# Cached sample scores of the index block: sixteen single units become eight pairs in two PSUM banks

## The edit

A list PAIRS_BEHIND names eight steps, and behind each of them two units are placed, an upper and a lower one. Behind steps 5 to 8, 11, 14, 17 and 20 there is none. The upper score goes to bank 7 and the lower to bank 4, and PE issues the two matmuls one after the other, without a wait between them. Ahead of a pair's scores stand the two sums of the pair before it. The two sums of the last pair follow step 20. The first unit gets a wait for zidx_copied of all nine tiles, because bank 4 held the projections until then. ACT's relu reads the bank that belongs to its unit; the list units_last goes away (it was empty).

```diff
+PAIRS_BEHIND = [9, 10, 12, 13, 15, 16, 18, 19]
...
-    units_behind, u = {n: [] for n in range(len(steps))}, 0
-    for n in range(5, len(steps)):
-        units_behind[n] = [u]
-        u += 1
-    units_last = list(range(u, len(UNITS)))
+    units_behind = {n: [] for n in range(len(steps))}
+    for p, n in enumerate(PAIRS_BEHIND):
+        units_behind[n] = [2 * p, 2 * p + 1]
...
                 if u == 0:
                     pe.wait_ge(s_qb, 1)
+                    pe.wait_ge(s_zi, NT)
                     pe.wait_ge(s_kit, layer * (16 * 2 * NPG) + 16 * 2 * NPG)
-                else:
+                elif rr_ == 0:
                     pe.wait_ge(s_zr, u)
                 part = slice(64 * rr_, 64 * rr_ + 64)
-                pe.matmul(bank(7), QB[part, g, :], kitc[part, g, 512 * a:512 * a + 512],
+                pe.matmul(bank((7, 4)[rr_]), QB[part, g, :], kitc[part, g, 512 * a:512 * a + 512],
                           start=True, stop=True).then_inc(s_zs, 1)
...
             def sample(u):
+                if u % 2:
+                    return
                 if u:
+                    sample_sum(u - 2)
                     sample_sum(u - 1)
                 sample_score(u)
+                sample_score(u + 1)
...
-            for u in units_last:
-                sample(u)
+            sample_sum(len(UNITS) - 2)
             sample_sum(len(UNITS) - 1)
...
-                act.activation(rs[:, u // 2 % 2, 512 * rr_:512 * rr_ + 512], bank(7), ACT.Relu).then_inc(s_zr, 1)
+                act.activation(rs[:, u // 2 % 2, 512 * rr_:512 * rr_ + 512], bank((7, 4)[rr_]), ACT.Relu
+                               ).then_inc(s_zr, 1)
```

## What the kernel has to compute

```python
def index_scores(qi, ki, wi):
    dots = jnp.einsum('bthd,bsd->bths', qi, ki)          # 8 heads of 32 channels
    return jnp.einsum('bth,bths->bts', wi, jax.nn.relu(dots))
```

```python
ki_past = cache_kidx[layer, page_table].reshape(DB, past, IDX_DIM)
ki_all = jnp.concatenate([ki_past, ki], axis=1)
score = index_scores(qi, ki_all, wi)                     # then top_k(score, 256)
```

## Where the time went without the edit

| What | Value |
|---|---|
| Median of 3 runs | 4019.4 us (4018.82 to 4027.4) |
| The profiled execution | 4021.43 us, its span 4019.6 us |
| PE busy | 3682.7 us (92%) |
| DVE busy | 2140.9 us (53%) |
| ACT busy | 1030.8 us (26%) |
| POOL busy | 1162.7 us (29%) |
| Mean granted TensorE clock | 0.937 of full speed |
| Index block, layer 0, step 9 to its end | 98.5 to 139.0 us of the span |

### Its profile

One profiled execution on the slowest core, in us unless ns is written; L12 is line 12 of the kernel. 1 busy time (PEld: TensorE's weight loads), 2 busy tenths in 40 slices (PEclk: granted clock), 3 DMA queues, 4 the chain that ended last, 5 costly groups with the idle time before them and its releaser, 6 DMA issues. The chain is left out here.

```text
span 4019.6 us, 51182 instructions
## 1 busy us (share of the span) xinstructions
PE 3682.7 (92%) x19290; PEld 2740.2 (68%) x19290; DVE 2140.9 (53%) x4297; ACT 1030.8 (26%) x2084; POOL 1162.7 (29%) x1039
## 2 busy tenths in 40 slices
PE   6999988899989999999799998888999799999996
PEld 4454664466658999999655446644766589999995
DVE  5999555553255333333669995554524543333335
ACT  3301233541222112221241112244412221212112
POOL 3014673312032122221330266533111322211213
PEclk9999957999999999999999998579999899999998
DMA  4111003541212111111021010044421121111101
GB/s 149 48 45 48 6 1 130 192 150 53 74 43 84 42 42 42 42 50 44 0 102 42 32 44 6 2 173 169 129 80 47 54 73 42 47 57 42 42 31 44
DMA packets 143028, 255.04 MB, mean 63 GB/s; under 512 B 24577, under 2 KB 76162, under 8 KB 142594
## 3 DMA queue, kind: packets, MB, share of 16 engines
q1 hardware_dynamic: 130562, 215.00, 15.7%
q0 software_dynamic: 12288, 37.76, 2.7%
HBM read 231.31 MB, written 21.42 MB: 63 GB/s over the span
## 5 line engine op out<-in xcount | busy, mean ns | idle before, releaser
L2560 PE MATMUL ps<-ffn_parts 128*128 128x384 f32 (+1 forms) x4608 | 777.9, 329 | 22.3 <-POOL ffn_parts L2652 22.3
L2560 PEld LDWEIGHTS ps<-ffn_parts 128*128 128x128 f32 x4608 | 773.4, 189 | 25.7 <-POOL ffn_parts L2652 23.2
L2577 PE MATMUL ps<-ffn_parts 128*128 128x512 f32 x3072 | 713.0, 391 | 5.9 <-DVE arena L2711 5.9
L2577 PEld LDWEIGHTS ps<-ffn_parts 128*128 128x128 f32 x3072 | 572.1, 188 | 137.7 <-DVE arena L2711 21.9
L2711 DVE TENSOR_TENSOR arena<-arena,ps 128x1024 f32<-128x1024 f32 x288 | 351.6, 1221 | 311.7 <-PE ps L2577 289.8
L922 PE MATMUL ps<-arena,arena_w 128*128 128x384 f32 (+1 forms) x1152 | 359.9, 476 | 3.6 <-PEq L454 2.6
L2657 POOL TENSOR_TENSOR ffn_parts<-arena,ffn_parts 128x1024 fp32r<-128x1024 f32 x64 | 153.9, 2405 | 579.3 <-ACT ffn_parts L2611 579.3
L931 PE MATMUL ps<-arena_w,arena 128*128 128x512 f32 (+3 forms) x864 | 318.6, 526 | 2.4 <-ACT mix_rest L1107 2.4
L922 PEld LDWEIGHTS ps<-arena,arena_w 128*128 128x128 f32 x1152 | 222.3, 194 | 141.0 <-issue 11.4
L328 DVE TENSOR_SCALAR_CACHE_REDUCE mix_rest<-mix_rest,small 128x384 bf16<-128x384 f32 (+4 forms) x330 | 278.8, 875 | 2.1
L2704 DVE TENSOR_TENSOR arena<-arena 128x384 f32<-128x384 f32 (+1 forms) x96 | 77.8, 836 | 360.9 <-ACT arena L2630 360.9
(11 more groups left out here) (328 smaller groups left out, 5279.4 us busy)
## 6 DMA issues: line engine op xcount, KB each, us to landing
arena<-in_w_down SPq DMA_DIRECT2D x32, 1024.0 KB, 7.6
arena_w<-in_w_in SPq DMA_DIRECT2D x10, 2048.0 KB, 8.4
arena_w<-in_kv SPq DMA_DIRECT2D x64, 256.0 KB
mix_rest<-in_kv SPq DMA_DIRECT2D x64, 256.0 KB
ffn_raw<-in_w_up SPq DMA_DIRECT2D x16, 1024.0 KB
arena<-in_w_up SPq DMA_DIRECT2D x16, 1024.0 KB, 5.9
out_y_prompt<-arena SPq DMA_DIRECT2D x3, 4096.0 KB, 15.6
arena<-out_y_prompt SPq DMA_DIRECT2D x2, 4096.0 KB, 14.0
```

Of the source, the lines that this page charges most:

```text
L2560: ins = pe.matmul(bank(3 * c + b, y - x), w[:, k, :], h[:, k, x:y], start=(k == 0 and h is HH and w is WH), stop=(k == KC - 1 and w is WL))
L2577: ins = pe.matmul(bank(b0 + a), u[:, c, tcol(t)], d[:, c, 512 * a:512 * a + 512], start=(c == 0 and u is UH and d is DH), stop=(c == FFC - ...
```

## On the chip

New time over old: 1.0024, so close to no change.

| | before | changed |
|---|---|---|
| Median | 4020.78 us (18 runs, 4010.93 to 4030.22) | 4032.07 us (18 runs, 4020.42 to 4038.07) |
| Ratio to before, 95% interval | | 1.0024 (1.0014 to 1.0033), 9.7 us (5.6 to 13.3) |
| The profiled execution, its span | 4021.43 us, 4019.6 us | 4033.61 us, 4031.8 us |
| Mean granted clock of TensorE | 0.937 | 0.932 |

The change made the kernel slower by about a quarter of a percent. Single executions of one kernel lie 10 to 20 us apart, so the ratios, which pair runs made side by side, are what kernels are compared by here.

A forecast was written before the change was run, and what follows sets the result against it. PE was taken to bound the kernel. Over both layers, 4.0 us of later block ends (waits less lead) plus 7.3 us of slow clock made 11.3 us on a median of 4019.4: 4030.7 us, range 4020 to 4038.

The forecast's parts named there:

- What bounds the kernel: From step 9 to the block's end PE sets the pace, busy 38.80 of 40.50 us, DVE 33.95.
- The pair at 1.06 us: Two unit scores in a row, 2.10 us on PE, become one pair of 1.06, eight times in each layer.
- The rival in which pairs don't overlap: Pairs take 2.10 us, so PE has 8.3 us more in each layer: 4040 us, chance 0.04.
- The lead at step 9, 4.6 us: With no units behind steps 5 to 8, score 9 starts at 94.6 instead of 99.19 us.
- The waits from step 9 on, 6.7 us: New PE waits for relus: 1.8 us behind step 11, 2.15 each behind 14 and 17, 0.6 between 9 and 10.
- The work from step 9 on: Scores 9 to 20: 14 sums and 8 pairs, 22.5 us, replace 11 sums and 11 unit scores, 22.6 us.
- The clock of the long stretch, 1.1 us: Half clock after PE's waits between 84.4 and 90.1 us costs 1.1 us in each layer, between 0.5 and 1.7.
- The clock of the gaps, 2.55 us: Behind steps 11, 14 and 17, one gap in two loses the clock at 1.7 us each: 2.55 per layer.
- Score 20 to the mixer block, 6.35 us: Behind score 20 the chain of relu, adds and mask stays as before; the block ends 6.35 us after that score starts.
- falls everywhere: Rival: clock falls in the long stretch and all three gaps, perhaps also ahead of the mixer block; 4037.5 us, chance 0.11.
- The clock holds: Rival: no new clock fall, only the waits stay, 4023.4 us; chance 0.25.
- The lead is kept: Rival: gaps behind steps 11, 14 and 17 do not open, the lead lasts to the end; 4010.4 us, chance 0.05.

The follow-up runs named there:

- e1: Kernel before, with two single units instead of a pair behind each of the change's eight steps; 4081.95 us, ratio 1.0168.
- e3: Changed kernel plus matmuls whose result nobody reads behind steps 5, 6 and 7; ratio 1.0021.
- e4: Changed kernel plus unread matmuls behind steps 5, 6, 7, 11, 14 and 17; 4024.26 us, ratio 1.0006.
- e6: Changed kernel with six sums moved behind steps 11, 14 and 17, plus unread matmuls behind steps 5 to 7; 4015.72 us, ratio 0.9984.
- e7: Changed kernel with its eight pairs at other steps, sums spread from step 10 on, unread matmuls behind steps 5 to 7; 4005.43 us, ratio 0.9951.
- e10: Changed kernel plus unread matmuls behind steps 5, 6, 7, 11, 14, 17 and behind the last sum; ratio 1.0000.
- e12: e6 plus three unread matmuls of 512 columns behind the last sum; 4011.89 us, ratio 0.9977.
- e2: Changed kernel with six sums moved from behind steps 12, 15 and 18 to behind steps 11, 14 and 17; 4020.61 us, ratio 0.9998.
- e8: Changed kernel plus three unread matmuls of 512 columns behind its last sum; ratio 1.0015.
- e9: e7 without the unread matmuls behind steps 5 to 7; 4007.56 us, ratio 0.9965.
- e11: Changed kernel as it is, measured again beside e10 on the same chip; ratio 1.0024.

## Afterwards

### Why the prediction was right, step by step

**What bounds the kernel: right.** In every run the order of PE's work, with its waits for relus, set the time of the index block, and DVE did not become the bound in the changed kernel (busy 33.94 of 47.20 us).

**The pair at 1.06 us: right.** 1.06 us (103.02 to 104.08). The rival in which pairs don't overlap (4040) falls, and e1 shows the price of single units at these places, 1.94 us each. This agrees with the Trainium skill, TensorEngine Tiling (Array Packing), section "Overview", which promises up to twice the rate to matmuls of at most 64 rows: here 2.10 to 1.06.

**The lead at step 9, 4.6 us: right at full clock, wrong as it ran.** The prediction had the projection 6.53 us after step 5; with the clock held (e3, e4, e6, e7, e10, e12) it is 6.58, and score 9 has a lead of 15.62 - 11.09 = 4.53 us. In the changed kernel the clock fell inside this stretch, and the lead was 15.62 - 13.68 = 1.94.

**The waits from step 9 on, 6.7 us: right.** From the timeline of the changed kernel: score 11 has done at 104.08 + 0.86 = 104.94, and the work behind score 12 starts at 107.57, 2.63 later and 1.77 more than score 12's own 0.86, for 1.8; score 18 takes 131.66 - 127.38 - 1.07 = 3.21 us, 2.14 more than its own 1.07, for 2.15; score 10 takes 101.16 - 99.71 = 1.45, 0.59 more, for 0.6. Score 15 stood under the slow clock; with 2.14 for it as for score 18 the waits sum to 6.6. The two places without units in steps 1 to 4 were the right rows to read these from.

**The work from step 9 on, "the work is the same": wrong by 1.0 us.** It was priced at 1.00 us a sum, from one sum between other things. Two sums in a row take 1.86 (101.16 to 103.02), 0.93 each; for 14 sums that is 1.0 us less. With it, score 9 to the mixer block grows by 45.53 - 40.10 = 5.4 us at full clock where 6.6 was said, and the schedule costs 0.9 us in a layer, not 2.0.

**The clock of the long stretch, 1.1 us: mis-sized, 2.6 and 2.4.** This is the step that failed most. The prediction took the middle of two cases: the slow time covers scores that wait anyway (0.5), or it covers the projection (1.7). Its model was the fall that the earlier trace rows show, 3.4 us long. Here the half clock lasted nearly 6.9 us, over steps 7, 8 and into the projection, and both costs came: 7.62 - 6.58 = 1.0 for the scores and 6.06 - 4.51 = 1.6 (5.92 - 4.51 = 1.4 in layer 1) for the projection. That nothing lay below the stretch in the rows was said; that a longer run of waits could be followed by a longer fall was not. The size is not fixed either: of the ten layers that ran with this stretch unfilled (changed, e2, e8, e9, e11), nine lost 2.4 to 2.9 us against the 11.09 of full clock, and one, layer 0 of e11, the 1.7 of the second case alone.

**The clock of the gaps, 2.55 us: the price right, the count not.** A fall in a gap costs 47.19 - 45.53 = 1.66 us, for the 1.7 taken. In both layers one gap of three lost the clock, not one in two. Over the eight layers with these gaps open (changed, e3, e8, e11) it was one in six of them, none in one and two in one: 8 of 24. Which one is not settled by the place alone: it was the one behind step 14 in the changed kernel, and the one behind step 11 in layer 0 of e8.

**Score 20 to the mixer block, 6.35 us: right.** 138.57 to 144.92, to the hundredth. The wait ahead of it grew to 3.34 us as the rival "falls everywhere" said, and the clock fell there in both layers, which the forecast had left out; the kernel before had one such fall, in layer 1.

**The sum.** Per layer 0.9 + 2.6 + 1.7 = 5.2 in place of 2.0 + 1.1 + 2.55 = 5.65, in both layers 10.2 in place of 11.3 (10.15 by the table, with the second layer's own stretch); what the front of the mixer block adds is not shown. The ratio says 9.7 (5.6 to 13.3). That the number came out as well as it did is partly luck: a schedule and a count of gaps that were too dear (1.1 and 0.85 us in a layer) made up for a stretch that was too cheap (1.5).

**The rivals.** "The clock holds", 4023.4, is what e10 built: 1.0000, 4 us less than its price, of which 2 us are the sums. "The lead is kept" fell by its own test: the waits from step 9 on are 6.6 us, not under 0.6. "It falls everywhere" was half right: one gap of three and the front. The rule of the Trainium skill that stood beside it, TensorE: Matmul & The Clock Gate, section "A second HAM failure mode: psum-queue depth-cycling", agrees with these rows in kind, short waits between groups of matmuls and a clock that goes down and up; read as this rival read it, a fall at every gap, it would have counted six falls in the gaps of two layers, and there were two.

### What to carry to other kernels

When a change makes work cheaper on the engine that sets the pace, ask for each step what that work stood behind: a step costs the longer of its own work and the way through the other engines, so the saving counts only where work was the longer, and the order of what is left is worth more than the saving (the same pairs gave 1.0024, 0.9998 and 0.9965, with only the places of pairs and sums changed). Where PE waits again and again for microseconds, price the slow clock after it as a term of its own, by the work that comes next, and not only for one short fall. If nothing useful can stand there, a matmul that nobody reads cost nothing here where it ended before the wait did (score 9 to the mixer block took 45.53 us in e4 with such matmuls in the gaps, and in layer 0 of e3 without).

### What the runs showed of the chip that was not expected

- Half clock in the index block is not always as short as in the earlier trace rows: 3.4 us in a gap, nearly 6.9 us after steps 5 and 6, and the last 25 us of the block in e1, where PE was busy 20.79 of 25.40 us, with waits of 0.69 us between the matmuls and 3.31 us at the end.
- Matmuls put into waits of PE held the clock at 1.00: in e4, from step 5 to the mixer block, PE is busy 12.70 of 12.70 and 41.73 of 45.50 us, against 2.10 of 3.50 in steps 5 and 6 of the changed kernel, after which it fell.
- A sum behind a sum takes 0.93 us, a sum between a score and a unit 1.00: an operation's price depends on its neighbours, by 7% here.
- A fall of the clock can be made up later: one at the mixer block's front put PE 1.69 us behind (120.16 for 118.47 us), and 259.10 us into the block nothing of it was left, since a fall that the kernel before had in between did not come.
